# An encoder layer on eight cores: output projection in 128-row tiles, final row scaling on VectorE, weights in two loads, last tile transposed on TensorE

**Trace summary.** The page is one execution under the profiler, slowest core; times in us unless marked ns, Lnnn a source line. Parts: engine busy times, 40 slices in busy tenths (PEclk is TensorE's granted clock), DMA queues, the critical chain, the costliest instruction groups (busy, mean ns, idle before and its releaser), DMA issues.

```text
span 595.1 us, 20075 instructions; the slowest of 8 cores (583.4 to 595.1 us)
## 1 busy us (share of the span) xinstructions
PE 514.3 (86%) x8080; PEld 331.8 (56%) x8080; DVE 363.7 (61%) x619; ACT 338.5 (57%) x413; POOL 257.7 (43%) x227
## 2 busy tenths in 40 slices
PE   0799999999999999998578988987888888889864
PEld 0354444444444444444467776876777777778641
DVE  1576112444357883876235778777775787787794
ACT  2464211211100123972578989888887888898852
POOL 2232000066687883000012275667573766765650
PEclk9999999999999999999988999999998999999996
DMA  8967935230218374007930001223122111011113
GB/s 155 280 236 125 216 80 118 43 64 4 69 17 196 72 81 62 1 6 233 200 134 11 13 13 47 74 83 82 44 53 73 47 48 45 14 47 40 46 48 115
DMA packets 25082, 49.61 MB, mean 83 GB/s; under 512 B 11936, under 2 KB 16160, under 8 KB 23712
## 3 DMA queue, kind: packets, MB, share of 16 engines
q1 hardware_dynamic: 21440, 36.73, 21.1%
q0 software_dynamic: 3264, 11.54, 12.6%
q10 hardware_dynamic: 288, 0.07, 0.1%
HBM read 43.07 MB, written 8.39 MB: 86 GB/s over the span
## 4 chain that ended last, share of the span: by engine, by line
PE 58%; issue 13%; ACT 12%; DVE 12%; DMA 3%; DVEq 0%; ACTq 0%; POOL 0%; SPq 0%; POOLq 0%
PE PS L207 23%; ACT Eb L436 12%; PE PS L324 9%; PE PS L214 9%; PE PS L252 5%; PE PS L307 4%; DVE at_o L616 4%; DMA xf<-x 3%; PE PS L341 2%; PE PS L295 2%; DVE ob L597 2%; DVE ob L599 1%; PE PS L352 1%; DVE at_o L612 1%; PE PS L184 1%
## 5 line engine op out<-in xcount | busy, mean ns | idle before, releaser
L436 ACT ACTIVATE Eb<-PS 128x1024 bf16<-128x1024 f32 x256 | 246.8, 1024 | 58.3 <-PE PS L307 53.6
L324 PE MATMUL PS<-Vg,Eb 64*128 64x129 bf16 x4096 | 155.9, 221 | 22.6 <-DVE ob L599 18.4
L324 PEld LDWEIGHTS PS<-Vg,Eb 64*128 64x128 bf16 x4096 | 130.6, 96 | 26.2 <-issue 25.8
L207 PE MATMUL PS<-hT,wsl 128*128 128x512 bf16 x640 | 138.3, 379 | 0.0
L307 PE MATMUL PS<-QT,KT 64*128 64x128 bf16 x2048 | 106.6, 219 | 23.3 <-ACT Eb L436 15.9
L207 PEld LDWEIGHTS PS<-hT,wsl 128*128 128x128 bf16 x640 | 62.6, 98 | 75.5
L307 PEld LDWEIGHTS PS<-QT,KT 64*128 64x128 bf16 x2048 | 76.4, 95 | 45.3 <-issue 34.4
L597 DVE COPY ob<-PS 128x258 f32<-128x258 f32 x64 | 27.3, 427 | 70.6 <-PE PS L324 69.1
L214 PE MATMUL PS<-wsl,hT 128*128 128x512 bf16 x248 | 57.7, 386 | 4.8 <-DMA wsl<-w_in 2.9
L341 PE MATMUL PS<-wout,hT 64*128 64x512 bf16 x448 | 58.9, 376 | 1.8 <-issue 1.7
L773 POOL TENSOR_TENSOR at_t<-at_o 128x512 f32<-128x512 f32 x15 | 26.6, 1775 | 74.4 <-DVE at_o L616 74.4
(11 more groups left out here) (100 smaller groups left out, 597.3 us busy)
## 6 DMA issues: line engine op xcount, KB each, us to landing
xf<-x SPq DMA_DIRECT2D x16, 512.0 KB, 21.6
xr<-x SPq DMA_DIRECT2D x16, 512.0 KB, 8.6
out<-xr SPq DMA_DIRECT2D x15, 512.0 KB, 2.8
wsl<-w_in POOLq DMA_DIRECT2D x7, 1024.0 KB, 11.4
u<-uT SPq DMA_DIRECT2D x32, 64.0 KB, 4.1
QT<-yt SPq DMA_DIRECT2D x16, 128.0 KB, 5.8
KT<-yt SPq DMA_DIRECT2D x16, 128.0 KB, 2.3
wpw<-w_pw POOLq DMA_DIRECT2D x4, 512.0 KB, 7.2
```

The source lines that it names most:

```text
L207: ins = pe.matmul(PA[:, g % 4, :], lhsT=wsl[:, slot, dt, col * 128:(col + 1) * 128], rhs=hT[:, dt, tc * 512:(tc + 1) * 512], start=(dt == ...
L324: ins = pe.matmul(PS[:, 4 + a, j * 256:j * 256 + 129], lhsT=Eb[64 * a:64 * a + 64, c % NE, j, i * 128:(i + 1) * 128], rhs=Vg[64 * a:64 * a ...
L436: act.activation(out=Eb[:, c % NE, :, :], in_=PS[:, 2 * (c % 2):2 * (c % 2) + 2, :], func=AF.Exp, scale=0.125).then_inc(s_e, 1)
```

**Starting point.**

| | before |
|---|---|
| median of 3 runs | 595.37 us (595.23 to 596.18) |
| profiled execution, its own time | 596.52 us |
| its span on the slowest core (core 7) | 595.1 us; the cores lie between 583.4 and 595.1 us |
| mean granted clock of TensorE, core 7 | 0.977 |
| busy PE / VectorE / ScalarE / GpSimd | 514.3 / 363.7 / 338.5 / 257.7 us |
| chain that ended last | PE 58%, issue 13%, ScalarE 12%, VectorE 12%, DMA 3% |
| `Eb` exponentials (L436) | 256, mean 1024 ns; 58.3 us idle before them |
| GpSimd scaling of finished rows (L803, L806) | 13 each, mean 2878 and 2352 ns |
| combining on VectorE (L616) | 64, mean 687 ns |
| residual additions (L641, L643) | 28 each, mean 682 and 692 ns |

**Computes.**

```python
h = rmsnorm(x, norm_g)
p = einsum("bsd,de->bse", h, w_in)          # a_val, a_glu, a_gate, q, k, v, b_gate: 512 columns each
y_a = conformer_conv_branch(...) * silu(a_gate)      # GLU, depthwise conv 31, layernorm, silu, w_pw
# differential attention: 4 heads, two score maps each, q/k dim 64, value dim 128
w = softmax(q1 @ k1.T / 8) - lam * softmax(q2 @ k2.T / 8)
o = rmsnorm(w @ v, head_norm_g) * 0.8                # per head
y_b = o * silu(b_gate)
x = x + concat([y_a, y_b]) @ w_out                   # 1024 -> 1024
return rmsnorm(x, final_norm_g)
```

**Change tried.** Four things change. The output accumulation of a half row is done by matmuls over all 128 rows into one PSUM bank (6 or 7 in turn) in place of pairs of 64 rows into two banks, so one addition to the residual takes the place of two; of the last four accumulations the first halves come ahead of the last tile's transpose. The scaling of finished rows by their factor and by the final gain moves from GpSimd (two operations over 1024 columns) to VectorE (one operation for each half of 512 columns), and the row squares move one step ahead. The output weights come in two loads of 4 feature tiles, the first into the slab freed earlier, and each residual tile is loaded two tiles ahead of the combination with a semaphore of its own. The last tile is transposed by TensorE and copied by ScalarE in place of the DMA transpose, and the head factors of its first two heads come from GpSimd.

Shortened diff:

```diff
     at_o, _ = sb("at_o", [128, 2, 4, 128], F32, at=Z_at + 28672)
     ob, _ = sb("ob", [128, 2, 2, 130], F32, at=Z_at + 32768)
     yb, _ = sb("yb", [128, NT, 512], BF16, at=sga_at)
-    wout, _ = sb("wout", [128, 8, D], BF16, at=W_at + 8192)
+    wout = [sb("wout%d" % i, [128, 4, D], BF16, at=W_at + 8192 * i)[0] for i in range(2)]
     fgB, _ = sb("fgB", [128, D], F32, at=u2_at + 12288)
     junk5, _ = sb("junk5", [128, D], BF16, at=Z_at + 34880)
-    xr_at = ([Z_at + 4096 * i for i in range(4)] + [Wc_at, Wc_at + 4096, W_at, W_at + 4096]
+    xr_at = ([Z_at + 4096 * i for i in range(4)] + [Wc_at, Wc_at + 4096, W_at + 16384, W_at + 20480]
              + [u2_at + 4096 * i for i in range(3)])
     xr = [sb("xr%d" % t, [128, D], F32, at=xr_at[t % NXR])[0] for t in range(NT)]
...
+        def out_mms(k, q, bank):
+            t, hf = k // 2, k % 2
+            for ft in range(4 * q, 4 * q + 4):
+                ins = pe.matmul(PS[:, bank, :], lhsT=yT[:, ft, t * 128:(t + 1) * 128],
+                                rhs=wout[q][:, ft - 4 * q, hf * 512:(hf + 1) * 512], start=(ft == 0), stop=(ft == 7),
+                                skip_group_check=True)
+            if q == 1:
+                ins.then_inc(s_po, 1)
+
         def out_half(m):
-            k, t, hf = m // 2, m // 4, m // 2 % 2
-            if m == 0:
-                pe.wait_ge(d_wout, 16)
+            k, q, t = m // 2, m % 2, m // 4
+            if m < 2:
+                pe.wait_ge(d_wout[q], 16)
                 pe.wait_ge(s_ya, 16)
-            if m % 4 == 0:
+            if m % 4 == 1:
                 pe.wait_ge(d_yt[t % 2], 16 * (t // 2 + 1))
-            if m % 2 == 0 and k > 0:
-                pe.wait_ge(s_res, k)
-            for ft in range(4 * (m % 2), 4 * (m % 2) + 4):
-                for a in range(2):
-                    ins = pe.matmul(PS[:, 6 + a, :], lhsT=yT[64 * a:64 * a + 64, ft, t * 128:(t + 1) * 128],
-                                    rhs=wout[64 * a:64 * a + 64, ft, hf * 512:(hf + 1) * 512], start=(ft == 0),
-                                    stop=(ft == 7), skip_group_check=True)
-            if m % 2 == 1:
-                ins.then_inc(s_po, 1)
-
-        def out_group(k):
-            t, hf = k // 2, k % 2
-            if hf == 0:
-                pe.wait_ge(d_yt[t % 2], 16 * (t // 2 + 1))
-            for ft in range(8):
-                ins = pe.matmul(PS[:, k - NK, :], lhsT=yT[:, ft, t * 128:(t + 1) * 128],
-                                rhs=wout[:, ft, hf * 512:(hf + 1) * 512], start=(ft == 0), stop=(ft == 7))
-            ins.then_inc(s_po, 1)
+            if q == 0 and k >= 2:
+                pe.wait_ge(s_res, k - 1)
+            out_mms(k, q, 6 + k % 2)
+
+        def transpose_last(p):
+            pe.wait_ge(s_res, 27 + p)
+            pe.wait_ge(s_n15, 2 * p + 2)
+            for i in range(2):
+                ins = pe.transpose(PBb[:, 2 + p, i * 128:(i + 1) * 128],
+                                   yb[:, NT - 1, (2 * p + i) * 128:(2 * p + i + 1) * 128], identb[:])
+            ins.then_inc(s_tr, 1)
 
         pe.wait_ge(d_y[0], 256)
         pe.wait_ge(d_y[1], 256)
@@ -373,7 +377,15 @@
             values(4 * r + 3)
         pe.wait_ge(s_e, NGRP)
         for k in range(NK, 2 * NT):
-            out_group(k)
+            out_mms(k, 0, k - NK)
+        pe.wait_ge(d_yt[0], 16 * 8)
+        for k in range(NK, NK + 2):
+            out_mms(k, 1, k - NK)
+        transpose_last(0)
+        transpose_last(1)
+        pe.wait_ge(s_tc, 2)
+        for k in range(NK + 2, NK + 4):
+            out_mms(k, 1, k - NK)
 
 
...
-            lo = 4 + 2 * p
-            act.wait_ge(s_l15, 2 * p + 2)
-            act.activation(out=small[:, LNA + lo:LNA + lo + 2], in_=small[:, SSA + lo:SSA + lo + 2], func=AF.Ln,
+        def head_factor_last():
+            act.wait_ge(s_l15, 4)
+            act.activation(out=small[:, LNA + 6:LNA + 8], in_=small[:, SSA + 6:SSA + 8], func=AF.Ln,
                            scale=1.0 / 128, bias=EPS).then_inc(s_a15, 1)
-            act.wait_ge(s_a15, 2 * p + 1)
-            act.activation(out=small[:, RSA + lo:RSA + lo + 2], in_=small[:, LNA + lo:LNA + lo + 2], func=AF.Exp,
+            act.wait_ge(s_a15, 1)
+            act.activation(out=small[:, RSA + 6:RSA + 8], in_=small[:, LNA + 6:LNA + 8], func=AF.Exp,
                            scale=-0.5).then_inc(s_a15, 1)
+
+        def copy_last(p):
+            act.wait_ge(s_tr, p + 1)
+            act.activation(out=yT[:, 4 + 2 * p:6 + 2 * p, (NT - 1) * 128:],
+                           in_=PBb[:, 2 + p, 0:256].rearrange("p (f i) -> p f i", f=2), func=AF.Copy).then_inc(s_tc, 1)
 
...
@@ -476,10 +492,11 @@
             act.activation(out=xr[t][:, 0:512], in_=xr[t][:, 0:512], func=AF.Copy,
                            scale=small[:, RS5 + t:RS5 + t + 1]).then_inc(s_fl, 1)
 
-        head_factor(0)
         act.wait_ge(s_ssq, 13)
         fin(13)
-        head_factor(1)
+        head_factor_last()
+        copy_last(0)
+        copy_last(1)
         fin(14)
         fin_last()
 
...
-            if k == 0:
-                dve.wait_ge(d_xr, 16 * NXR)
-            if t >= NXR and hf == 0:
-                dve.wait_ge(d_xq[t - NXR], 16)
-            if k < NK:
-                dve.tensor_tensor(out=part, in0=PS[:, 6, :], in1=part, op=ALU.add).then_inc(s_ra, 1)
-                dve.wait_ge(s_ra, k + 1)
-                dve.tensor_tensor(out=part, in0=PS[:, 7, :], in1=part, op=ALU.add).then_inc(s_res, 1)
-            else:
-                dve.tensor_tensor(out=part, in0=PS[:, k - NK, :], in1=part, op=ALU.add).then_inc(s_res, 1)
+            if hf == 0:
+                dve.wait_ge(d_xr[t], 16)
+            acc = PS[:, 6 + k % 2, :] if k < NK else PS[:, k - NK, :]
+            dve.tensor_tensor(out=part, in0=acc, in1=part, op=ALU.add).then_inc(s_res, 1)
 
...
-            dve.wait_ge(s_a15, 2 * p + 2)
+            dve.wait_ge(s_a15 if p else s_p15, 2)
             for i in range(2 * p, 2 * p + 2):
                 ins = dve.scalar_tensor_tensor(out=at_o[:, 1, i, :], in0=at_o[:, 1, i, :],
                                                scalar=small[:, RSA + 4 + i:RSA + 5 + i], in1=hgB[:],
...
+            part = xr[t][:, u * 512:(u + 1) * 512]
+            if t == 0:
+                dve.wait_ge(d_fg, 16)
+            dve.wait_ge(s_frs, 2 * t + 2)
+            dve.scalar_tensor_tensor(out=part, in0=part, scalar=small[:, RS5 + t:RS5 + t + 1],
+                                     in1=fgB[:, u * 512:(u + 1) * 512], op0=ALU.mult, op1=ALU.mult).then_inc(s_fin, 1)
 
         def final_norm(t):
             dve.wait_ge(s_f, 3 * (t - 13) + 3)
@@ -687,14 +706,17 @@
                 residual((b - LAG - 1) // 2)
             if b % 2 == 0:
                 combine(b // 2 - 1)
+            if b % 4 == 3 and b >= LAG + 3 and b < NR - 1:
+                row_squares((b - LAG - 3) // 4)
             if b % 4 == 0 and b >= LAG + 4 and b < NR:
-                row_squares((b - LAG - 4) // 4)
+                final_half((b - LAG - 4) // 4, 0)
+            if b % 4 == 1 and b >= LAG + 5:
+                final_half((b - LAG - 5) // 4, 1)
             if b == NR - 1:
                 last_sum(0)
+                last_gate(0)
         last_sum(1)
-        last_gate(0)
         last_gate(1)
-        dve.wait_ge(d_fg, 16)
         residual(28)
         residual(29)
...
+        pool.dma_start(out=wout[0][:], in_=w_out.rearrange("p (ft d) -> p ft d", ft=8)[:, 0:4, :]).then_inc(d_wout[0], 16)
         pool.wait_ge(s_pw, 4)
-        pool.dma_start(out=wout[:], in_=w_out.rearrange("p (ft d) -> p ft d", ft=8)).then_inc(d_wout, 16)
+        pool.dma_start(out=wout[1][:], in_=w_out.rearrange("p (ft d) -> p ft d", ft=8)[:, 4:8, :]).then_inc(d_wout[1], 16)
 
...
             pool.tensor_tensor(out=small[:, RS5 + t:RS5 + t + 1], in0=small[:, LN5 + t:LN5 + t + 1],
                                in1=small[:, MHALF:MHALF + 1], op=ALU.pow).then_inc(s_frs, 1)
 
-        def final_norm(t):
-            pool.wait_ge(s_frs, 2 * t + 2)
-            pool.tensor_scalar(out=xr[t][:], in0=xr[t][:], scalar1=small[:, RS5 + t:RS5 + t + 1], scalar2=None,
-                               op0=ALU.mult).then_inc(s_fin, 1)
-            pool.wait_ge(s_fin, t + 1)
-            pool.tensor_tensor(out=xr[t][:], in0=xr[t][:], in1=fgB[:], op=ALU.mult).then_inc(s_pout, 1)
+        def head_factor_last():
+            pool.wait_ge(s_l15, 2)
+            pool.tensor_scalar(out=small[:, LNA + 4:LNA + 6], in0=small[:, SSA + 4:SSA + 6], scalar1=1.0 / 128,
+                               scalar2=EPS, op0=ALU.mult, op1=ALU.add).then_inc(s_p15, 1)
+            pool.wait_ge(s_p15, 1)
+            pool.tensor_tensor(out=small[:, RSA + 4:RSA + 6], in0=small[:, LNA + 4:LNA + 6],
+                               in1=small[:, MHALF:MHALF + 2], op=ALU.pow).then_inc(s_p15, 1)
 
         pool.wait_ge(s_ya, 16)
         pool.wait_ge(s_mem, 4)
-        pool.wait_ge(d_fg, 16)
         for t in range(NT - 1):
-            square(t)
```

(69 more changed lines are left out.)

**Estimate beforehand.** It took ScalarE's exponentials, plus TensorE's once-per-tile wait for value banks drained late, to set the loop's pace. Thirteen tiles gave 14 us, the end some 4: together 18, so 595.4 becomes about 577 us, between 570 and 586.

**Outcome.** The edit saved 2.9% of the run time.

The changed kernel takes 578.22 us (median of 4 runs, 576.4 to 579.71) beside 595.3 us for the one before on the same chip: ratio 0.9709, 95% interval 0.9676 to 0.9742, so 17 us less. The profiled execution took 579.06 us; its slowest core (core 3) spans 577.8 us, the others 567.3 to 573.5 us, with granted clocks of 0.985 to 0.997.

What follows compares the result with a forecast made beforehand.

Steps and rivals of the forecast that it cites:

- The main cause it named: Attention loop, once per tile: GpSimd's row scaling delays VectorE's combine pair; TensorE waits 1.48 us, about 1.0 us of it removable.
- Size of that term: Attention loop: thirteen tiles at 1.0 to 1.1 us give 14 us; with the whole wait gone, 19.
- the sentence that the 128-row accumulation costs nothing by itself: Output matmuls: 128-row accumulation streams as many columns as pairs of 64 rows, so no cost by itself.
- its strongest rival: Array switches drain TensorE, 0.6 us in each of 56 rounds; 23 us lost, about 600 us; slower overall given 0.05.
- The loads: Weight and residual loads: splitting the one and spreading the other move nothing on the path.
- The end: After the last gate: 1.0 us from the transpose plus 3.2 from eight early matmuls, less 0.5: some 4 us.
- The forecast's price of a matmul: Last tile's output matmuls: sixteen in 6.43 us, 0.40 each, so eight done beforehand count 3.2 us.
- The expected loss of 0.5 us in VectorE's queue: Kernel's end: VectorE's queue and the added wait for GpSimd's factor of the last tile may cost 0.5 us.

**Why the prediction was right on the whole and wrong in three of its terms.**

The forecast was 577 us, 18 us less than 595.4; measured were 578.2 us, 17 us less. The main cause it named is the one that the runs show, but that the sum came out is luck: two errors cancel. Below, a drain is VectorE's copy of the value banks, once a round, which frees them for TensorE; a tile is four rounds, one of them long; and the loop is counted from its 9th drain to its 64th.

**Main cause, right: GpSimd's scaling of finished rows held up VectorE's combine operations, and through them TensorE.** The prediction read in one tile of the old kernel that the two VectorE operations that combine the heads took 2.18 us instead of 0.61 while GpSimd ran its gate and then a multiply of 2.88 us, and that TensorE then stood 1.48 us for the drained value banks. In the changed kernel the pair takes 1.32 us, and TensorE's wait for the drain fell from 15.3 us (11 waits) to 0.8 us (2 waits) in the loop of the slowest core. Moving the scaling alone, in the kernel before, brought the long round of each tile from 5.71 to 4.85 us and the kernel to 0.9898 of its time, 6 us less; the loop lost 7.8 us, as much as the whole change gave there. In the changed kernel, scaling on GpSimd again brought the long round back to 5.71 us and the kernel to 0.995 of the time of the one before, in place of 0.9709 (14 us more), or, with the row squares in their new place, to 1.011. The way back costs more than the move gave in the old kernel, in good part because VectorE still made two residual additions per half row there: with the scaling on top of them one other round of a tile rose by 0.34 us. The Trainium skill says in "Advanced Engine Details and Errata", VectorE Performance Modes, that the second SBUF port of VectorE is shared with GpSimd, and that GpSimd instructions and those of VectorE in a two-port mode block each other; the trace agrees that the two engines hold each other up, with the pair at 2.18 us beside the gate and a GpSimd multiply, 1.32 beside the gate alone, and 0.61 with GpSimd idle. In which mode these operations ran, no run here shows.

**Size of that term, too large.** Expected were 1.0 to 1.1 us a tile and 14 us in all. The long round gave 0.86 us, just what the combine pair got shorter (2.18 to 1.32), and 0.4 of it went back into other rounds: a tile went from 17.44 to 16.98 us, and the loop from 244.5 to 236.9 us, 7.6 us less. Thirteen tiles at 0.86 us would be 11 us. The step that failed is the sentence that the 128-row accumulation costs nothing by itself, since it streams as many columns: it costs the 0.4 us a tile that went back. But that alone doesn't explain the missing time, since with the 64-row pairs in its place the loop took 236.8 us all the same; the forecast also had no term for what else TensorE would then wait for.

**The full array does cost TensorE time, 0.2 us a round.** In the old kernel the output matmuls start 0.22 us after the scores ahead of them and the next scores 0.86 us later (489.77, 489.99, 490.85 on TensorE); in the new one it is 0.33 and 0.97 us (479.31, 479.64, 480.61 us). The weight load of those scores began 0.20 us ahead of them in the old kernel (490.65) and together with them in the new one (480.61). With 64-row pairs put back alone the rounds fell from 4.16 to 3.94 us and a tile to 16.56. The Trainium skill has the rule in "TensorEngine Tiling (Array Packing)", Key Properties: a change of the tiling mode drains TensorE. The runs agree, at 0.11 us for each of two changes. The prediction held this only as its strongest rival, at 0.6 us a round; it is a third of that. In the loop it takes the slack that TensorE had: ScalarE's exponentials, back to back for 15.7 us before, now pause 0.17 us in every round. For the kernel as a whole the cost doesn't show: with the pairs the ratio was 0.9673 beside 0.9709, the intervals overlap, and the loop took 236.8 us beside 236.9. Standstills of TensorE, 7.6 us a core beside 1.2, took back the 5.9 us that the rounds gave. All 35 of them that are over 0.8 us end 1.1 to 1.65 us after a packet with TensorE's next instructions has arrived, so it was waiting for instructions; why these came late isn't shown.

**The loads, missed.** The prediction said that splitting the weight load and spreading the residual loads move nothing on the path. They gave 4.5 us. With the loads in bulk again, as before, the kernel took 0.9785 of the time of the one before instead of 0.9709, and the first eight rounds of attention took 41.8 us instead of 36.8. TensorE and ScalarE wait for none of the loaded data there. TensorE stands still in the middle of a group of score matmuls, for 2.0 and 2.6 us on one core in the old kernel and 3.7 and 2.8 us with the bulk loads, with no releaser in the trace, while the DMA engines are busy for 68 to 78% of the window (33% in the changed kernel). What it waits for there are its own instructions, which come through a DMA queue too: packets of 16 KB, one for every 249 to 255 instructions of TensorE. With the bulk loads all 21 standstills of over 0.8 us in the first rounds (6.8 us a core) end 1.2 to 1.6 us after such a packet has arrived, and so do the seven that are left in the changed kernel (2.6 us a core). The Trainium skill describes this refill, in blocks of 16 KiB, in "Runtime: NRT & Kernel Launch", Instruction fetch mechanics, and calls its cost mostly hidden; here, beside the loads, it is not. The packets took about 1 us with and without the bulk loads, so they started late; what they stood behind stays open.

**The end, right in size.** Expected were 4 us: 1.0 from the transpose on TensorE, 3.2 from eight matmuls done ahead, 0.5 given back. The trace has 1.49 us (2.54 to 1.05 from the last gate to the matmuls) and 3.0 us (6.43 to 3.41) on the slowest core, and 4.8 us in all from the last drain to the end. The forecast's price of a matmul, 0.40 us, came from the old kernel, where the granted clock was 0.50 (1.2 GHz) behind a wait of 6.6 us; with a wait of 0.6 us in the changed one, four of the eight cores took 1.9 us for all eight, 0.22 us each. The expected loss of 0.5 us in VectorE's queue is hidden: the stretch from the last values to the end of the last gate got shorter, 7.58 to 7.06 us, but with the scaling alone moved it was 5.98 us, so the rest of the change cost 1.1 us there. With the old end put back alone the timed kernel lost 2.4 us, and the stretch from the last drain to the end 4.0; the transpose, the matmuls done ahead and the factor from GpSimd were not tested one by one.

So the sum was 14 + 4 = 18 us, and the measured one is 7.6 in the loop, 4.8 in its first rounds and 4.8 at the end, less 1.1 us that the stretch ahead of the first drain was longer: 16.1 us by medians of the stretches, 17 us timed. A loop gain twice too high stood for the gain of the loads that was left out.

**What to carry to other kernels.**

Read the duration of one instruction against the same instruction elsewhere: a VectorE operation that takes 1.24 us in one place and 0.23 in another may be waiting for GpSimd, so look at what GpSimd runs beside it. Moving the GpSimd work to VectorE can pay even though VectorE is the busier engine, as long as TensorE waits for VectorE's result. Where such operations are moved or put back, look at what else lands beside them; a row-square operation moved one step made the same GpSimd work cost twice as much (a tile of 18.8 instead of 17.9 us). Loads that nobody waits for can still cost time by when they run: spread them, and look for gaps without a releaser in the stretch where they land, and for the instruction packets beside them.

**What the runs showed of the hardware that was not expected.**

- Going between 64-row tiles and the full array costs about 0.11 us each way, with the same number of streamed columns.
- VectorE operations on tiny operands are held up as well: a multiply of 128x2 elements took 1.24 us beside GpSimd's gate and 0.23 us elsewhere. Those that read PSUM were not: in the old kernel the copy out of the value banks took 0.43 us and a residual addition 0.68 us beside GpSimd's 2.88 us multiply, as elsewhere.
- With 2 MB of weights and eleven 0.5 MB tiles loaded at the start of the loop, TensorE stood still two or three times for 1.2 to 4.5 us on every core in the first rounds, in the middle of a group with its operands long in place, waiting for its instructions.
- Of 193 standstills of TensorE of over 0.8 us without a releaser, in eight kernels, 190 end 1.1 to 1.65 us after a 16 KB packet of its instruction queue has arrived. With 64-row pairs the largest sit in the same rounds on all 8 cores. Why those packets come late stays open.
- After 6.6 us without work TensorE ran matmuls of 512 columns at 0.43 us each, at a granted clock of 0.50; after 0.6 us it ran them at 0.22 us each on four of the eight cores.
